# Part of the post-norms of block 2 on GpSimd, with weights put into ScalarE's copies

**Trace summary.** How to read it: one execution, slowest core, us unless ns; L and a number is a source line. 1 busy time by engine, 2 the same in 40 slices (tenths; PEclk the granted TensorE clock), 3 DMA queues, 4 the chain that set the end, 5 groups by cost and what they waited for, 6 DMA issues and landing times.

```text
span 3411.0 us, 39539 instructions
## 1 busy us (share of the span) xinstructions
PE 3277.6 (96%) x16052; PEld 2517.0 (74%) x16052; DVE 1492.5 (44%) x2167; ACT 1198.5 (35%) x1760; POOL 765.8 (22%) x401
## 2 busy tenths in 40 slices
PE   6999999999999999999999899999999979999998
PEld 4657767777665776777777577888887759868886
DVE  3562143132356114313269745322335789653234
ACT  3533233233343323323331254111113558532222
POOL 4302434443330333433411000000000138400000
PEclk9999999999999999999999999999999989999999
DMA  6403435444340354455434311222221110123332
GB/s 231 136 26 93 149 105 157 145 141 155 112 135 19 118 160 161 150 185 165 126 92 122 80 47 47 68 63 62 62 65 48 45 30 1 32 68 90 102 90 71
DMA packets 429895, 337.26 MB, mean 99 GB/s; under 512 B 16637, under 2 KB 411223, under 8 KB 417428
## 3 DMA queue, kind: packets, MB, share of 16 engines
q1 hardware_dynamic: 428272, 334.23, 32.3%
q0 software_dynamic: 1248, 0.46, 0.1%
q10 hardware_dynamic: 196, 0.07, 0.0%
HBM read 319.58 MB, written 2.10 MB: 94 GB/s over the span
## 4 chain that ended last, share of the span: by engine, by line
PE 89%; DVE 6%; ACT 2%; issue 1%; SPq 1%; DMA 0%; DVEq 0%; ACTq 0%
PE PS L423 24%; PE PS L424 24%; PE PS L425 24%; PE PS L584 2%; PE PS L510 2%; PE PS L734 1%; PE PS L889 1%; PE PS L1003 1%; PE PS L1014 1%; PE PS L563 1%; PE PS L923 1%; PE PS L1036 1%; PE PS L1038 1%; PE PS L1037 1%; SPq L2381 1%
## 5 line engine op out<-in xcount | busy, mean ns | idle before, releaser
L423 PE MATMUL PS<-Hh,Wh 128*128 128x512 f32 x2208 | 876.8, 397 | 13.9 <-DVE Hl L1278 9.7
L424 PE MATMUL PS<-Hl,Wh 128*128 128x512 f32 x2208 | 862.0, 390 | 0.0
L425 PE MATMUL PS<-Hh,Wl 128*128 128x512 f32 x2208 | 861.4, 390 | 0.0
L2311 POOL TENSOR_TENSOR Wl<-raw,Wh 128x1024 fp32r<-128x1024 f32 (+2 forms) x254 | 568.5, 2243 | 1130.9 <-ACT Wh L1863 1130.9
L1863 ACT ACTIVATE Wh<-raw 128x1024 fp32r<-128x1024 f32 (+2 forms) x442 | 436.5, 988 | 403.8 <-PE PS L425 395.1
L423 PEld LDWEIGHTS PS<-Hh,Wh 128*128 128x128 f32 x2208 | 415.8, 188 | 138.8 <-issue 74.1
L425 PEld LDWEIGHTS PS<-Hh,Wl 128*128 128x128 f32 x2208 | 415.8, 188 | 87.9
L424 PEld LDWEIGHTS PS<-Hl,Wh 128*128 128x128 f32 x2208 | 416.0, 188 | 67.4 <-issue 3.6
L1187 DVE TENSOR_TENSOR Wl<-raw,Wh 128x1024 fp32r<-128x1024 f32 (+3 forms) x188 | 217.7, 1158 | 388.9 <-ACT Wh L1863 388.4
L1769 DVE SCALAR_TENSOR_TENSOR cv<-PS,vcols,cv 128x510 f32<-128x510 f32 (+1 forms) x176 | 123.7, 744 | 296.1 <-ACT cv L2233 296.1
L423 PE MATMUL PS<-g_h,Wh 128*128 128x512 f32 x528 | 210.7, 399 | 0.8 <-DVE g_l L1316 0.6
(11 more groups left out here) (359 smaller groups left out, 4996.6 us busy)
## 6 DMA issues: line engine op xcount, KB each, us to landing
raw<-in_ffn_w SPq DMA_DIRECT2D x108, 512.0 KB, 3.8
mod_w<-in_w_mod SPq DMA_DIRECT2D x48, 1024.0 KB, 5.2
raw<-in_w_up SPq DMA_DIRECT2D x88, 512.0 KB, 3.8
mod_w<-in_w_ada SPq DMA_DIRECT2D x40, 1024.0 KB, 5.8
raw<-in_w_in SPq DMA_DIRECT2D x62, 512.0 KB, 4.0
UQ<-U SPq DMA_DIRECT2D x128, 99.4 KB, 2.2
raw<-in_w_down SPq DMA_DIRECT2D x32, 384.0 KB, 3.4
raw<-in_conv_w_pw SPq DMA_DIRECT2D x24, 512.0 KB, 4.6
```

Source lines behind the costliest of these rows:

```text
L423: pe.matmul(o, wh, xh, start=start, stop=False, skip_group_check=True)
L424: pe.matmul(o, wh, xl, start=False, stop=False, skip_group_check=True)
L425: return pe.matmul(o, wl, xh, start=False, stop=stop, skip_group_check=True)
L2311: pool.tensor_tensor(low, src, high.bitcast(F32), ALU.subtract).then_inc(*mark("w_low_pool", one[0]))
```

**Old kernel.**

| what | value |
|---|---|
| median of 3 runs | 3415.53 us (3413.94 to 3415.94) |
| the profiled execution's own time | 3412.85 us |
| its span | 3411.0 us |
| TensorE busy | 3277.6 us (96%) |
| VectorE busy | 1492.5 us (44%) |
| ScalarE busy | 1198.5 us (35%) |
| GpSimd busy | 765.8 us (22%) |
| chain that ended last | TensorE 89%, VectorE 6%, ScalarE 2% |
| gap after the convolution's projection | 2037.3 to 2068.5 us, GpSimd busy 0.00 |
| gap after the first feed-forward | 2622.1 to 2651.9 us, GpSimd busy 0.00 |
| gap after the attention's projection | 2997.1 to 3021.7 us, GpSimd busy 0.00 |

**Reference program.**

```python
def rmsnorm(x, g):
    xf = x.astype(jnp.float32)
    y = xf * lax.rsqrt(jnp.mean(xf * xf, axis=-1, keepdims=True) + EPS)
    return (y * g.astype(jnp.float32)).astype(x.dtype)
...
        x = x + g_x * rmsnorm(yx, norm_g[i, 1])
        if need_ctx:
            ctx = ctx + g_c * rmsnorm(yc, norm_g[i, 1])

        fx = rmsnorm(x, norm_g[i, 2]) * (1.0 + scf_x) + shf_x
        x = x + gf_x * rmsnorm(swiglu(fx, ffn_w1[i], ffn_w3[i], ffn_w2[i]), norm_g[i, 3])
        if need_ctx:
            fc = rmsnorm(ctx, norm_g[i, 2]) * (1.0 + scf_c) + shf_c
            ctx = ctx + gf_c * rmsnorm(swiglu(fc, ffn_w1[i], ffn_w3[i], ffn_w2[i]), norm_g[i, 3])
```

**Modification.** In the three post-norms after the convolution, the first feed-forward and the attention, GpSimd multiplies chunks 5 to 7 of x by the root, in place, and adds them; after the first two it does so for all chunks of the context too. VectorE keeps chunks 0 to 4 of x and the context's root. The gain is put in by ScalarE: in the copies out of PSUM after the convolution (the bias times the gain is made once by VectorE) and after the attention, and by extra in-place operations on YB after the first feed-forward. The post-norm that ends the kernel stays as it was.

```diff
+    X_BY_POOL, rooted = range(KD - 3, KD), {}
+    def x_ready(tag, c):
+        by_pool_too = tag != ("ffn", DEPTH - 1, "x") and (tag[-1] == "c" or c in X_BY_POOL)
+        return ready("x_pool" if by_pool_too else "x_new", tag, c)
...
-            for c in range(KD):
+            for c in range(KD if tag == ("ffn", DEPTH - 1, "x") else X_BY_POOL[0]):
                 i, o = tmp(("post", tag, c), ring)
                 t = own(scaled(o[:, 0:n], src[:, c, 0:n], gg(c), n, s=s))
...
+            for v in range(2):
+                i = dve.tensor_tensor(gained_bias[v], vec("b_pw2", 0, KD), DER[2, 0][:, 2 * KD:3 * KD, v], ALU.mult)
+            i.then_inc(*mark("gained_bias"))
...
-            for s in ("x", "c"):
-                post_norm((*tag, s), NS[s], YB[:, :, 0:SEQ] if s == "x" else YB[:, :, SEQ:],
-                          lambda c: col(2, l, s, what, c), "both")
+            post_norm((*tag, "x"), SEQ, YB[:, :, 0:SEQ], lambda c: col(2, l, "x", what, c), "both")
+            rstd(("ss", ("post", (*tag, "c"))), CTX, D)
...
-                evict(job, YB[:, j, :], BOTH, ACT.Identity, vec("b_pw2", j))
+                act.wait_ge(*ready("gained_bias"))
+                if j in X_BY_POOL:
+                    act.activation(YB[:, j, 0:SEQ], bank(job), ACT.Identity, bias=gained_bias[0][:, j:j + 1],
+                                   scale=DER[2, 0][:, 2 * KD + j, 0:1])
+                else:
+                    act.activation(YB[:, j, 0:SEQ], bank(job), ACT.Identity, bias=vec("b_pw2", j))
+                act.activation(YB[:, j, SEQ:], bank(job, BOTH)[:, SEQ:], ACT.Identity, bias=gained_bias[1][:, j:j + 1],
+                               scale=DER[2, 0][:, 2 * KD + j, 1:2]).then_inc(*empty(job))
...
                         squares_of_y(("ffn", 0), j)
+                        if j in X_BY_POOL:
+                            act.activation(YB[:, j, 0:SEQ], YB[:, j, 0:SEQ], ACT.Identity, scale=DER[2, 0][:, 3 * KD + j, 0:1])
+                        act.activation(YB[:, j, SEQ:], YB[:, j, SEQ:], ACT.Identity, scale=DER[2, 0][:, 3 * KD + j, 1:2])\
+                           .then_inc(*mark("y_gained_both", j))
...
-            evict(("wo2", j), Y2[:, j, :], SEQ)
+            evict(("wo2", j), Y2[:, j, :], SEQ, *((ACT.Identity, None, DER[2, 1][:, 2 * KD + j, 0:1]) if j in X_BY_POOL else ()))
...
+        def post_norm(tag, src, chunks):
+            s, prev = tag[-1], None
+            n, x, r = NS[s], XS[s], STATS[s][3]
+            pool.wait_ge(*rooted["ss", ("post", tag)])
+            if tag[0:2] == ("ffn", 0):
+                pool.wait_ge(*ready("y_gained_both", KD - 1))
+            def add(c, t):
+                pool.wait_ge(*t)
+                pool.tensor_tensor(x[:, c, 0:n], x[:, c, 0:n], src[:, c, 0:n], ALU.add).then_inc(*mark("x_pool", tag, c))
+            for c in chunks:
+                t = own_sum(pool.tensor_tensor(src[:, c, 0:n], src[:, c, 0:n], r[:, 0:n], ALU.mult), tag, c)
+                if prev:
+                    add(*prev)
+                prev = c, t
+            add(*prev)
+        for tag in (("conv",), ("ffn", 0)):
+            post_norm((*tag, "x"), YB[:, :, 0:SEQ], X_BY_POOL)
+            post_norm((*tag, "c"), YB[:, :, SEQ:], range(KD))
...
+        post_norm(("att", "x"), Y2, X_BY_POOL)
```

More of the change, by code:

```diff
@@ L288, in write @@
     rs = [small[:, 16 + i:17 + i] for i in range(3)]
+    gained_bias = [small[:, 48 + KD * v:48 + KD * (v + 1)] for v in range(2)]
     ri = [small[:, 24 + i:25 + i] for i in range(3)]
@@ L1248, in rstd @@
             dve.wait_ge(*done_)
-            newton[s] = done_
+            newton[s] = rooted[job] = done_
         def sum_squares(tag, c):
@@ L1985, in ffn_both @@
         def ffn_both():
-            norms_to_h("f", 0, lambda c: ready("x_new", ("conv", "c"), c))
+            norms_to_h("f", 0, lambda c: x_ready(("conv", "c"), c))
             for lo, hi in F_GROUPS:
@@ L2041, in attention_inputs @@
         def attention_inputs():
-            norms_to_h("n", 1, lambda c: ready("x_new", ("ffn", 0, "c"), c))
+            norms_to_h("n", 1, lambda c: x_ready(("ffn", 0, "c"), c))
             jobs = attention_jobs
@@ L2252, in _ @@
         conv_both()
-        squares_of_x(("f", 0, "x"), SEQ, lambda c: ready("x_new", ("conv", "x"), c))
+        squares_of_x(("f", 0, "x"), SEQ, lambda c: x_ready(("conv", "x"), c))
         ffn_both()
-        squares_of_x(("n", 1, "x"), SEQ, lambda c: ready("x_new", ("ffn", 0, "x"), c))
+        squares_of_x(("n", 1, "x"), SEQ, lambda c: x_ready(("ffn", 0, "x"), c))
         attention_inputs()
@@ L2292, in _ @@
             square((("post", ("att", "x")), j), bank(("wo2", j)), SEQ)
-            evict(("wo2", j), Y2[:, j, :], SEQ)
+            evict(("wo2", j), Y2[:, j, :], SEQ, *((ACT.Identity, None, DER[2, 1][:, 2 * KD + j, 0:1]) if j in X_BY_POOL else ()))
         root(("ss", ("post", ("att", "x"))), SEQ)
-        squares_of_x(("f", 1, "x"), SEQ, lambda c: ready("x_new", ("att", "x"), c))
+        squares_of_x(("f", 1, "x"), SEQ, lambda c: x_ready(("att", "x"), c))
         ffn_2(1, "x")
@@ L2332, in own, with own_sum @@
             return ready("ctx_parts", *event)
-        pool.wait_ge(*ready("x_new", ("ffn", 0, "x"), KD - 1))
+        def own_sum(inst, *event):
+            inst.then_inc(*mark("y_pool", *event))
+            return ready("y_pool", *event)
+        def post_norm(tag, src, chunks):
[16 more added lines that the diff above has]
+            post_norm((*tag, "c"), YB[:, :, SEQ:], range(KD))
+        pool.wait_ge(*ready("x_pool", ("ffn", 0, "c"), KD - 1))
+        pool.wait_ge(*ready("x_new", ("ffn", 0, "x"), X_BY_POOL[0] - 1))
         pool.wait_ge(*ready("head_scaled", "k2", "c", KVH // 2 - 1))
@@ L2444 @@
 ql_low minus_abs log_part log_terms stick_w ysb_high neg_max p_scaled pt_used ym_high merged merged_high
-merged_low head_scaled high_parts low_parts ctx_parts v_high v_low pt2_high neg_max2 p2_scaled sum_inverse pt2_used y2_high y2_low stored dve_chain act_chain""".split()
+merged_low head_scaled high_parts low_parts ctx_parts v_high v_low pt2_high neg_max2 p2_scaled sum_inverse pt2_used y2_high y2_low x_pool y_pool gained_bias y_gained_both stored dve_chain act_chain""".split()
 NAMES = ("x c positions w_ada b_ada g_norm1 w_in b_in g_q_lat w_uq g_kv_lat w_ukv g_q_head g_k_head w_branch_mla "
```

**Outcome.** Slower: a run takes 0.59% more time than it did.

| kernel | median us | kernel before, same chip | ratio, 95% interval |
|---|---|---|---|
| changed kernel | 3435.35 | 3414.74 | 1.0059 [1.0046, 1.0072] |

The change makes the kernel slower by 20.6 us between the medians; the ratio, 0.59%, is taken over all runs and not from the medians. Its profiled execution took 3435.87 us with a span of 3434.1 us. GpSimd is busy 820.7 us (765.8 before), but VectorE, from which the work was taken, is still busy 1493.7 us (1492.5 before) with 48 instructions fewer.

A forecast was written before the change was run, and what follows sets the result against it. The prediction took TensorE's sums to pace the squares after convolution and feed-forward, and x to be awaited after attention. Terms 0, +1.0 and -1.0 us, +0.3 us with small terms, gave 3415.8 us, between 3412.8 and 3419.2.

The forecast's parts named there:

- The step that failed: In the three gaps: GpSimd takes about 1.25 us per 128x512 operation; after attention VectorE finishes at 3009.1, GpSimd at 3010.3 us.
- After the convolution, "nothing is won, at worst +0.5 us": Gap after the convolution: squares already wait for TensorE; GpSimd's last context chunk ready near 2063.1 us; 0, at worst +0.5 us.
- After the first feed-forward, "+1.0 us by ScalarE's weights": Gap after the first feed-forward: ScalarE's weighting of YB costs about 1 us and reaches the last square, +1.0 us.
- After attention, "-1.0 us": Gap after attention: squares wait for x; TensorE then paces sums at about 0.96 us each, ending near 3013.9, -1.0 us.
- The rival: GpSimd at half speed beside VectorE: context some 5 us late twice, x about 4 us late once, 3430 us; slower 0.06.

**Why the prediction was wrong.**

**The main cause.** While GpSimd reads two tiles of SBUF and VectorE reads two tiles of SBUF, each holds the other up: instead of 0.6 to 0.7 us on VectorE and 1.22 us on GpSimd, each gets one 128x512 operation done per 1.67 us. With the kernel before and unneeded multiplications on GpSimd in the three gaps, VectorE stretched in the same way and the kernel lost 0.41% [0.26, 0.56]; with fills, which read nothing, it lost nothing (0.9994 [0.9983, 1.0004]). The changed kernel lost 0.59%.

**The step that failed** is the one that gave GpSimd 1.25 us for an operation and let VectorE go on at its own pace beside it (five chunks of x after attention by 3009.1 us, GpSimd's three by 3010.3, counted in the trace before). Each price was right alone: GpSimd took 1.22 us for 128x512 when it followed VectorE, and 0.68 us for 128x256 when VectorE idled. It was wrong to use both for the same stretch. The trace of the kernel before shows what happens when the two meet, in other stages than the three gaps. During the head norms ahead of block 2's attention, GpSimd subtracts pairs of SBUF tiles, and the same VectorE line that makes the post-norm's temporary takes 1.66 us there (kernel before, timelines of GpSimd and VectorE):

```profile
2719.75 3.31 POOL L2343 TENSOR_TENSOR k_lo<-k_ctx,k_hi 64x512 fp32r<-64x512 f32 x2
```

```profile
2720.24 1.66 DVE L1247 SCALAR_TENSOR_TENSOR stat_r<-stat_t,stat_y 128x512 f32<-128x512 f32 x1
2721.94 1.66 DVE L1264 SCALAR_TENSOR_TENSOR heads_in<-heads_in,vcols,stat_r 128x512 f32<-128x512 f32 x1
```

And of the 43 operations that finish a root of 128x512, 19 took 2.72 to 2.77 us, each beside one of GpSimd's operations on 128x1024 weights, where 0.69 us is the time without it (count, busy us, mean ns, idle before):

```profile
L1247 DVE SCALAR_TENSOR_TENSOR stat_r<-stat_t,stat_y 128x512 f32<-128x512 f32 x43 | 70.2, 1633 | 1.5
```

In the gaps after the convolution and the first feed-forward GpSimd had been idle, so there nothing was stretched (kernel before, one line's instructions: ns min/median/max, first and last start us):

```profile
L1264 DVE SCALAR_TENSOR_TENSOR both_tmp<-YB,der,stat_r x16: 746/747/752, 2042.9 to 2634.1; 128x512 f32<-128x512 f32 x16
```

and in the changed kernel:

```profile
L1272 DVE SCALAR_TENSOR_TENSOR both_tmp<-YB,der,stat_r x10: 736/1748/1855, 2043.6 to 2646.6; 128x512 f32<-128x512 f32 x10
```

**What it does to the sum.** After the convolution, six operations on GpSimd made six of VectorE take 10.1 us (2043.6 to 2053.7) instead of 3.8 us at 0.63 us each. The six that left VectorE would have cost it 3.8 us there. So VectorE lost 6.3 us to save 3.8, and that is all of the expected gain and 2.5 us more.

**After the convolution, "nothing is won, at worst +0.5 us".** The squares of x did wait for TensorE before, as read, so there was no gain to be had. But the gap grew by 6.8 us: the chunks of x came late enough to delay the squares, and the context's root was ready 3.2 us later than in the kernel before, of which 0.7 us arose ahead of the first chunk. GpSimd's context followed, five of its sixteen operations stretched to 1.13 us by the next root of x, and ended near 2070.6 us instead of the forecast 2063.1.

**After the first feed-forward, "+1.0 us by ScalarE's weights".** The weights do delay the weight copy by 1.0 us, but with the weights alone the whole kernel measured 1.0002 [0.9992, 1.0012], and this gap with its tail grew by 0.4 us. So the delay of 1.0 us reached the products with 0.4 us only. In the changed kernel the gap grew by 8.5 us, and its chain runs as after the convolution: VectorE's stretched chunks of x, then GpSimd's context.

**After attention, "-1.0 us".** This is the one place where x was awaited, and it grew by 7.5 us. VectorE's third chunk came 16.3 us after the products' end instead of 10.0. TensorE waited for squares and then summed the last six chunks in 8.26 us at a mean granted clock of 0.66, where the forecast's 0.96 us a chunk would make 5.8 us. In the kernel before, with nothing but unneeded multiplications on GpSimd added, this gap grew by 7.4 us, nearly the same.

**A second cause.** In the two gaps with a context GpSimd's own pace counts too. With only the context on GpSimd, which then starts when VectorE has finished x, these gaps grew by 5.1 and 5.5 us and the kernel measured 1.0041 [1.0029, 1.0054]: after the convolution sixteen operations took 13.2 us on GpSimd, where VectorE had needed 5.9 us, and only some 2.3 us of that is stretch (five at 1.13 instead of 0.68 us). With GpSimd's work on x held back until VectorE's five chunks were added, those chunks ran at VectorE's own pace and the kernel still measured 1.0061 [1.0046, 1.0076], as the later start of GpSimd's work costs about as much. So the mutual hold-up is shown as the cause of the loss after the attention, and it can cost 0.41% by itself; how the growth of the other two gaps divides between it and GpSimd's pace is not shown.

**The rival** of the prediction, GpSimd at half speed beside VectorE with 3430 us (slower had a chance of 0.06), named the right pair of engines and nearly the size, but only one side of it. GpSimd went from 1.22 to 1.67 us; VectorE, which it left at its own pace, went from 0.63 to 1.67 us and is the engine that the squares wait for first. The chance was too small: the prediction took its prices from rows in which each engine works alone, though the trace before had the rows of 1.66 and 2.77 us.

**What the Trainium skill says.** The Trainium skill, "SBUF — State Buffer", section "Who interferes with whom", says that a VectorE instruction with two SBUF inputs contends with a GpSimd instruction that reads SBUF, and not with one that only writes it. The traces agree on both halves: 1.75 us beside multiplications, 0.68 to 0.75 us beside fills. By the Trainium skill, the same page, section "SBUF: two separate sides", the shared port pair is an exclusive lock held for the whole instruction; here a pair takes 1.67 us and the two alone, start to start, 0.63 and 1.22 us, a sum of 1.85 us, so the pair is nearly but not quite serial.

**What to carry to other kernels.**

Do not price an operation moved from VectorE to GpSimd by rows in which either engine works alone: look for a row in which both read two SBUF tiles at once, and without one count the two as taking turns. The trace of the kernel before had such rows (VectorE 1.66 us instead of 0.75, 2.77 instead of 0.69), in other stages than the one that was changed. In the changed kernel each GpSimd operation beside VectorE cost VectorE about 1.05 us (1.67 less 0.63), more than the 0.63 us that VectorE needed to do it itself. And where a chain takes chunks in order, the engine with the first chunks must not be slowed for the sake of the last ones.

**What the runs showed of the hardware.**

- GpSimd's fill of 128x1536 in fp32 took 1.38 us, and 14.3 us of fills beside VectorE left its operations at 0.68 to 0.75 us.
- A VectorE operation on 128x512 lengthens GpSimd's on 128x256 from 0.68 to 1.13 us.
- The kernel before pays for the same meeting already: three of its 2.7 us root operations (at 485.2, 886.9 and 1327.1 us) lie in the chain that ended last. What it would give to keep them apart was not tried.
- VectorE was not held up by GpSimd in the attention of the kernel before, where one of its inputs lies in PSUM and GpSimd scales `p` in SBUF. Groups by shape, VectorE, 2789 to 2830 us (count, busy us, mean ns, idle before):

```profile
L1820 DVE TENSOR_TENSOR pt_lo<-PS,pt_hi 128x512 fp32r<-128x512 f32 x15 | 10.1, 672 | 0.0
L1830 DVE TENSOR_TENSOR q_parts<-y_out,q_parts 64x512 fp32r<-64x512 f32 x3 | 3.0, 993 | 0.0
```

and GpSimd in the same stretch, timeline:

```profile
2789.53 10.94 POOL L2356 TENSOR_SCALAR p<-p,small 128x768 f32<-128x768 f32 x5
```

The second of VectorE's rows has both inputs in SBUF, and its three operations took 0.99 us in the mean, where 0.69 us is the shortest of that line. That a post-norm like the one moved here, with its root or its temporary in PSUM, would escape the stretch was not tried.
